# The closing norm of a two-layer decoder step, made inside the last iteration of its second FFN

**Trace summary.** How to read it: one execution, slowest core, us unless ns; L and a number is a source line. 1 busy time by engine, 2 the same in 40 slices (tenths; PEclk the granted TensorE clock), 3 DMA queues, 4 the chain that set the end, 5 groups by cost and what they waited for, 6 DMA issues and landing times. The chain is left out here.

```text
span 2569.6 us, 39663 instructions
## 1 busy us (share of the span) xinstructions
PE 2393.0 (93%) x14980; PEld 2061.4 (80%) x14980; DVE 1151.9 (45%) x2605; ACT 670.6 (26%) x1193; POOL 573.5 (22%) x404
## 2 busy tenths in 40 slices
PE   4889999999999998989969996698999999999997
PEld 3679999999999965366624443497999999999995
DVE  6664333333333352668835662415533333333336
ACT  2151111111111042567346671204211111111102
POOL 2203122211222005100045652210222112221111
PEclk8999999999999999989989998899999999999998
DMA  9712111011111034063130048501210111111101
GB/s 403 285 68 82 50 49 46 22 46 49 49 49 49 0 126 121 9 222 108 37 92 13 20 129 271 210 1 50 83 41 25 49 49 49 49 49 49 49 0 68
DMA packets 69172, 206.60 MB, mean 80 GB/s; under 512 B 9588, under 2 KB 31636, under 8 KB 56532
## 3 DMA queue, kind: packets, MB, share of 16 engines
q1 hardware_dynamic: 58992, 185.20, 20.1%
q0 software_dynamic: 6080, 15.19, 1.8%
q10 hardware_dynamic: 4004, 4.96, 0.6%
HBM read 188.52 MB, written 16.13 MB: 80 GB/s over the span
## 5 line engine op out<-in xcount | busy, mean ns | idle before, releaser
L748 PE MATMUL ps<-f_hhi,f_whi 128*128 128x352 f32 x2112 | 682.6, 323 | 3.6 <-DVE f_hlo L295 3.6
L749 PE MATMUL ps<-f_hhi,f_wlo 128*128 128x352 f32 x2112 | 676.8, 320 | 0.0
L750 PE MATMUL ps<-f_hlo,f_whi 128*128 128x352 f32 x2112 | 676.5, 320 | 0.0
L718 POOL TENSOR_TENSOR f_wlo<-f_raw,f_whi 128x2048 fp32r<-128x2048 f32 x62 | 285.2, 4602 | 1224.4 <-ACT f_whi L677 1040.8
L80 DVE SCALAR_TENSOR_TENSOR xT<-ps,mod,xT 128x352 f32<-128x352 f32 (+1 forms) x552 | 314.1, 572 | 206.5 <-PE ps L770 121.4
L748 PEld LDWEIGHTS ps<-f_hhi,f_whi 128*128 128x128 f32 x2112 | 396.0, 188 | 7.6 <-DVE f_hlo L295 6.5
L749 PEld LDWEIGHTS ps<-f_hhi,f_wlo 128*128 128x128 f32 x2112 | 397.0, 188 | 0.0
L750 PEld LDWEIGHTS ps<-f_hlo,f_whi 128*128 128x128 f32 x2112 | 395.7, 187 | 0.0
L768 PE MATMUL ps<-f_ahi,f_whi 128*128 128x352 f32 x1056 | 340.6, 323 | 0.0
L769 PE MATMUL ps<-f_ahi,f_wlo 128*128 128x352 f32 x1056 | 338.3, 320 | 0.0
L770 PE MATMUL ps<-f_alo,f_whi 128*128 128x352 f32 x1056 | 338.0, 320 | 0.0
(11 more groups left out here) (317 smaller groups left out, 2839.8 us busy)
## 6 DMA issues: line engine op xcount, KB each, us to landing
f_raw<-in_ffn SPq DMA_DIRECT2D x66, 1024.0 KB, 4.8
ada_raw<-in_ada SPq DMA_DIRECT2D x18, 2048.0 KB, 12.3
arena<-in_ckv SPq DMA_DIRECT2D x56, 256.0 KB, 3.2
xT<-in_ada SPq DMA_DIRECT2D x12, 1024.0 KB, 5.7
ai_w<-in_win SPq DMA_DIRECT2D x6, 1024.0 KB, 7.3
xT<-in_ckv SPq DMA_DIRECT2D x24, 256.0 KB, 2.7
xT<-in_xT SPq DMA_DIRECT2D x8, 528.0 KB, 7.7
x<-xT SPq DMA_DIRECT2D x8, 528.0 KB, 13.8
```

The source lines that it names most:

```text
L718: pool.tensor_tensor(wlo[:, a, :], raw[:, a % 2, :], whi[:, a, :].bitcast(F32), ALU.subtract).then_inc(w_lo, 1)
L748: pe.matmul(c.ps[:, bank, 0:CH], hi[:, k, side, :], hhi[:, k, col], start=(k == 0), stop=False)
L749: pe.matmul(c.ps[:, bank, 0:CH], lo[:, k, side, :], hhi[:, k, col], start=False, stop=False)
L750: last = pe.matmul(c.ps[:, bank, 0:CH], hi[:, k, side, :], hlo[:, k, col], start=False, stop=(k == KD - 1))
```

**Starting point.**

| what | value |
|---|---|
| median of 3 runs | 2565.94 us (2565.53 to 2567.43) |
| the profiled execution's own time | 2571.24 us |
| its span in the trace | 2569.6 us |
| TensorE busy | 2393.0 us (93%) |
| VectorE busy | 1151.9 us (45%) |
| ScalarE busy | 670.6 us (26%) |
| GpSimd busy | 573.5 us (22%) |
| mean granted TensorE clock | 0.974 |

**Computes.**

```python
def rmsnorm(x, g):
    xf = x.astype(jnp.float32)
    xf = xf * lax.rsqrt(jnp.mean(xf * xf, axis=-1, keepdims=True) + RMS_EPS)
    return xf.astype(x.dtype) * g

def run_trunk(...):
    for i in range(DEPTH):
        ...
        x = x + gt * swiglu(h, ffn_w_in[i], ffn_w_out[i])
    y = rmsnorm(x, final_g)
```

**Modification.** The phase behind the second FFN goes away, and its work is written into `ffn_phase` for the second layer. The last of the 11 iterations is taken out of the loops of TensorE and VectorE. In it ScalarE squares each tile of x once its residual is added, into a ring of four tiles that the FFN already has, and GpSimd adds the eight squares of a chunk one after the other. TensorE makes one product with ones a chunk: those of the first two chunks stand behind the third down tile of the chunk that follows, the last at the end. VectorE makes the first chunk's variance and reciprocal and the second chunk's variance between residuals; the rest stands behind the last residual. ScalarE instead of GpSimd multiplies the two tiles a chunk that GpSimd finishes by the norm's gain. The result is written over x, in `xT`, and stored from there. The square root's table is loaded ahead of the squares.

```diff
--- before.py
+++ after.py
@@ -642,7 +642,21 @@
         gate_ready, up_ready, down_ready = sem("gate_ready"), sem("up_ready"), sem("down_ready")
         silu_ready, gated, a_step, a_ready = sem("silu_ready"), sem("gated"), sem("a_step"), sem("a_ready")
         added, rstep = sem("added"), sem("rstep")
+        closing = layer == 1
+        BASE, PT = (N - 1) * GD, 2
+        DT = KD - PT
+        g0 = SUBS * MT + SUBS * KD + KD
+        csq_ready, csq_added, csum_ready = sem("csq_ready"), sem("csq_added"), sem("csum_ready")
+        cvar_ready, cstd_ready, crstd_ready = sem("cvar_ready"), sem("cstd_ready"), sem("crstd_ready")
+        xg_ready, y_dve, y_pool, y_out = sem("xg_ready"), sem("y_dve"), sem("y_pool"), sem("y_out")
         src = d.ffn[layer]
+
+        def cols(ch):
+            return slice(ch * CH, (ch + 1) * CH)
+
+        def csum(ch):
+            return c.ps[:, 6 + ch % 2, 0:CH]
+
         block = ctx.enter_context(nc.Block())
 
         FIRST = [(a, ch) for ch in range(NCH) for a in range(2)]
@@ -660,6 +674,15 @@
 
                     sp.wait_ge(w_lo, i * 3 + (3, 2, 4)[a])
                     sp.dma_start(raw[:, a % 2, :], src[bass.ds(i * 3 + 3 + a, 1)].rearrange("a p n -> (a p) n")).then_inc(raw_ready[a % 2], 16)
+            if closing:
+                for ch in range(NCH):
+                    for h in range(2):
+                        t = slice(DT * h // 2, DT * (h + 1) // 2)
+                        sp.wait_ge(y_dve, DT * ch + DT * (h + 1) // 2)
+                        sp.dma_start(d.o_yT[t, :, cols(ch)].rearrange("j p n -> p j n"), c.xT[:, t, cols(ch)]).then_inc(y_out, 16)
+                    sp.wait_ge(y_pool, PT * (ch + 1))
+                    sp.dma_start(d.o_yT[DT:KD, :, cols(ch)].rearrange("j p n -> p j n"), c.xT[:, DT:KD, cols(ch)]).then_inc(y_out, 16)
+                sp.wait_ge(y_out, 16 * 3 * NCH)
 
         def raw_count(a, i):
             return (i * 16 + 16) if a == 1 else (i * 32 + (16 if a == 0 else 32))
@@ -711,6 +734,34 @@
                 split_hi(2, i + 1)
             silus(0, 6, N - 1)
 
+            def close_square(ch, j):
+                n = KD * ch + j
+                act.wait_ge(added, BASE + n + 1)
+                if n < 4:
+                    act.wait_ge(gated, 6 * N)
+                else:
+                    act.wait_ge(csq_added, (KD - 1) * ((n - 4) // KD) + max((n - 4) % KD, 1))
+                act.activation(sg[:, n % 4, :], c.xT[:, j, cols(ch)], ACT.Square).then_inc(csq_ready, 1)
+
+            def close_std(ch):
+                act.wait_ge(cvar_ready, ch + 1)
+                act.activation(norm.rstd[:, cols(ch)], norm.rstd[:, cols(ch)], ACT.Sqrt).then_inc(cstd_ready, 1)
+
+            def close_gain(ch):
+                act.wait_ge(csq_ready, KD * (ch + 1))
+                for j in range(DT, KD):
+                    act.activation(c.xT[:, j, cols(ch)], c.xT[:, j, cols(ch)], ACT.Copy, scale=c.vec[:, g0 + j:g0 + j + 1]).then_inc(xg_ready, 1)
+
+            if closing:
+                act.activation(norm.hs[:, 0, 0:1], c.ones[:, 0:1], ACT.Sqrt)
+                for ch in range(NCH):
+                    for j in range(KD):
+                        close_square(ch, j)
+                        if ch and j == 2:
+                            close_std(ch - 1)
+                    close_gain(ch)
+                close_std(NCH - 1)
+
         @block.gpsimd
         def _(pool):
             def split_lo(a, n):
@@ -722,13 +773,27 @@
             with pool.Fori(1, N) as i:
                 for a in range(3):
                     split_lo(a, 3 * i + a)
+            if closing:
+                for ch in range(NCH):
+                    for j in range(1, KD):
+                        n = KD * ch + j
+                        pool.wait_ge(csq_ready, n + 1)
+                        if j > 1:
+                            pool.wait_ge(csq_added, (KD - 1) * ch + j - 1)
+                        first = sg[:, (n - 1) % 4, :] if j == 1 else norm.rstd[:, cols(ch)]
+                        pool.tensor_tensor(norm.rstd[:, cols(ch)], first, sg[:, n % 4, :], ALU.add).then_inc(csq_added, 1)
+                for ch in range(NCH):
+                    pool.wait_ge(crstd_ready, ch + 1)
+                    pool.wait_ge(xg_ready, PT * (ch + 1))
+                    for j in range(DT, KD):
+                        pool.tensor_tensor(c.xT[:, j, cols(ch)], c.xT[:, j, cols(ch)], norm.rstd[:, cols(ch)], ALU.mult).then_inc(y_pool, 1)
 
         @block.tensor
         def _(pe):
             for ch in range(NCH):
                 norm.pe_sums(pe, ch)
 
-            def iteration(i, first):
+            def iteration(i, first, final=False):
                 for n, (a, ch) in enumerate(FIRST if first else LATER):
                     pe.wait_ge(w_lo, 3 * i + (a + 1))
                     hi = whi[:, a, :].rearrange("p (k s m) -> p k s m", k=KD, s=2)
@@ -769,9 +834,21 @@
                             pe.matmul(c.ps[:, q % 6, 0:CH], lo[:, k, w], ahi[:, k, col], start=False, stop=False)
                             last = pe.matmul(c.ps[:, q % 6, 0:CH], hi[:, k, w], alo[:, k, col], start=False, stop=(k == 1))
                         last.then_inc(down_ready, 1)
+                        if final and ch and m == 2:
+                            close_sum(ch - 1)
+
+            def close_sum(ch):
+                pe.wait_ge(csq_added, (KD - 1) * (ch + 1))
+                if ch == 2:
+                    pe.wait_ge(cvar_ready, 1)
+                pe.matmul(csum(ch), c.ones[:, :], norm.rstd[:, cols(ch)], start=True, stop=True).then_inc(csum_ready, 1)
+
             iteration(0, True)
-            with pe.Fori(1, N) as i:
+            with pe.Fori(1, N - 1 if closing else N) as i:
                 iteration(i, False)
+            if closing:
+                iteration(N - 1, False, True)
+                close_sum(NCH - 1)
 
         @block.vector
         def _(dve):
@@ -788,9 +865,13 @@
                 if n >= 1:
                     dve.wait_ge(a_ready, i * 6 + n)
 
-            def residuals(i):
+            def residuals(i, final=False):
                 for ch in range(NCH):
                     for m in range(KD):
+                        if final and ch and m == 3:
+                            close_variance(ch - 1)
+                        if final and ch == 1 and m == 4:
+                            close_invert(0)
                         q = ch * KD + m
                         dve.wait_ge(down_ready, i * GD + (q + 1))
                         if q >= 1 and ch == 2:
@@ -824,11 +905,41 @@
             for n in range(2, 6):
                 gating(n, *FIRST[n], 0)
             residuals(0)
-            with dve.Fori(1, N) as i:
+
+            def close_variance(ch):
+                dve.wait_ge(csum_ready, ch + 1)
+                dve.tensor_scalar(norm.rstd[:, cols(ch)], csum(ch), 1.0 / D, EPS, ALU.mult, ALU.add).then_inc(cvar_ready, 1)
+
+            def close_invert(ch):
+                dve.wait_ge(cstd_ready, ch + 1)
+                dve.reciprocal(norm.rstd[:, cols(ch)], norm.rstd[:, cols(ch)]).then_inc(crstd_ready, 1)
+
+            def close_tiles(ch, first, last):
+                dve.wait_ge(crstd_ready, ch + 1)
+                for j in range(first, last):
+                    x = c.xT[:, j, cols(ch)]
+                    dve.scalar_tensor_tensor(out=x, in0=x, scalar=c.vec[:, g0 + j:g0 + j + 1], in1=norm.rstd[:, cols(ch)],
+                                             op0=ALU.mult, op1=ALU.mult).then_inc(y_dve, 1)
+
+            with dve.Fori(1, N - 1 if closing else N) as i:
                 for n, (a, ch) in enumerate(LATER):
                     gating(n, a, ch, i)
                 residuals(i)
-            dve.wait_ge(added, N * GD)
+            if closing:
+                for n, (a, ch) in enumerate(LATER):
+                    gating(n, a, ch, N - 1)
+                residuals(N - 1, True)
+                dve.wait_ge(added, N * GD)
+                close_invert(1)
+                close_tiles(0, 0, 2)
+                close_variance(2)
+                close_tiles(0, 2, 4)
+                close_invert(2)
+                close_tiles(0, 4, DT)
+                close_tiles(1, 0, DT)
+                close_tiles(2, 0, DT)
+            else:
+                dve.wait_ge(added, N * GD)
 
 
 def load_index_pages(eng, c, d, part, ready, first=0, last=PAGES):
@@ -2007,101 +2118,6 @@
             dve.wait_ge(added, 6 * NU)
 
 
-def final_phase(nc, c, d):
...
 def build(nc, d):
     with ExitStack() as ctx:
         sb = lambda n, s, dt=F32: ctx.enter_context(nc.sbuf_tensor(n, s, dt))
@@ -2167,7 +2183,6 @@
             output_projection_phase(nc, c, d)
         clear_sems()
         ffn_phase(nc, c, d, 1)
-        final_phase(nc, c, d)
 
 
 OUTS = {"o_yT": (KD, P, T), "o_pool_p": (KD, P, PST), "o_pool_s": (KD, P, NB, PST + NT),
```

**Forecast.** TensorE paces the last iteration, VectorE the work behind the last residual: 2.5 + 19.8 + 4.2 = 26.5 us replaces 35.4, 8.9 us less, 2557.0 us; plus 0.3 us for slowed residuals gives 2557.3 us, range 2554.0 to 2561.0 us.

**Outcome.** Change in run time: -0.27%.

| kernel | median (lowest to highest), runs |
|---|---|
| before | 2568.85 us (2565.53 to 2574.66), 11 |
| changed | 2560.81 us (2558.08 to 2564.75), 11 |

The changed kernel takes 0.9973 of the time before (95% interval 0.9963 to 0.9982): 4.6 to 9.5 us less, 6.9 us in the middle. The two medians lie 8.0 us apart; the text goes by the ratio and its interval. The median of before is 2.9 us above that of the three runs from which the prediction started.

What follows compares the result with a forecast made beforehand.

Steps and rivals of the forecast that it cites:

- a wait of VectorE goes away: Closing norm behind the last residual: VectorE idles 7.76 us before the first variance, then is busy nearly without a gap.
- That the sums leave TensorE: Last iteration and closing norm: 21 products with ones of some 0.77 us leave TensorE, and GpSimd adds tiles instead.
- should just keep up: GpSimd's 7 adds a chunk need 7.5 us, about eight down tiles, ending 1 to 2 us behind the last square.
- The feared 2 us an add: Rival: beside VectorE's residuals GpSimd's adds take about 2 us, TensorE waits, kernel about 2572 us; slower had chance 0.03.
- The last residual 2.5 us later: Last iteration of the second FFN: sums between down products and unabsorbed VectorE work delay the last residual by 2.5 us.
- two sums between the down products (1.5 us): Last iteration, TensorE: two products with ones stand between the down products and delay the last residual by 1.5 us.
- what VectorE cannot absorb of a reciprocal and the variances (1 us): Between residuals: variance and reciprocal of 2.35 us on VectorE are not all absorbed, 1 us.
- 0.3 us, kept apart: Last iteration: 0.3 us added for residuals slowed by GpSimd's steady reads of the same memory.
- 19.8 us from the last residual to the last tile: VectorE behind the last residual: two reciprocals, a variance and the tiles, with collisions with GpSimd, take 19.8 us.
- the last 14 tiles: VectorE behind the third reciprocal: 14 tiles at 0.75 us and half a microsecond for GpSimd collisions, 11.0 us.
- A tail of 4.2 us: From the last tile to the end of the span: it stays 4.2 us.

**Why the prediction was wrong in its terms and near in its sum.**

- **Main cause: a wait of VectorE goes away.** The forecast of 2557.3 us from 2565.94, 8.6 us less, had the cause right. Squares and sums used to stand behind the last residual, and VectorE idled 9.33 us there; now it idles 0.04 us. The stretch from the first residual of the last iteration to the end shrank from 57.91 to 50.17 us, 7.7 us, and the whole time to 0.9973 (0.9963 to 0.9982). With the squares held back until the last residual, and the sums, variances and reciprocals with them, the stretch took 64.6 us.
- **That the sums leave TensorE: right.** With TensorE summing each tile between the down products, and GpSimd adding nothing, the stretch took 56.1 us. Overlap alone is worth 1.8 us of the 7.7; the adds on GpSimd, on top of it, are worth the other 6.0. A product cost TensorE 0.59 us there, less than the 0.77 forecast.
- **GpSimd "should just keep up": right in its rate, not in effect.** GpSimd's adds took 0.94 us, starts 1.09 us apart when they followed each other, where 1.07 was forecast, and the last ended 1.0 us behind the last square, as forecast. The feared 2 us an add did not come. But TensorE waited 1.46 us for the second sum.
- **The last residual 2.5 us later: this step failed, it was 5.8 us.** Three terms were priced: two sums between the down products (1.5 us), what VectorE cannot absorb of a reciprocal and the variances (1 us), and 0.3 us, kept apart, for residuals slowed by GpSimd. The starts of the residuals give what each cost.
  - Around the two sums 2.9 us were lost: 1.2 for the two products at 0.59 us, and 1.7 that TensorE waited for GpSimd (0.23 and 1.46 us). The forecast had no term for that wait.
  - The reciprocal cost the residuals 0.05 us directly: five residuals behind it caught up. Its 2.3 us also came ahead of a square that GpSimd waited for, which by an estimate from the rows is what made the second sum late.
  - The narrow adds cost 2.9 us, ten times the 0.3 kept. The eight adds over the 32 sample columns, with two operands in SBUF, took 4.4 us in place of 1.5, as they waited for GpSimd's adds. With one operand in PSUM they took 0.19 us each beside the same adds, the last residual came 2.4 us earlier and the end 2.0.
- **19.8 us from the last residual to the last tile: also failed, it was 16.75.** The error is nearly all in the last 14 tiles, forecast at 11.0 us and measured at 8.26. The forecast took 0.75 us a tile from a row of six that lasted 4.50 us. That was a mean of two kinds, as these rows of the kernel before show (VectorE's timeline, three tiles beside GpSimd's multiplies and three without):

```profile
2545.43 3.02 DVE L2092 SCALAR_TENSOR_TENSOR fin_y<-xT,vec,fin_rstd 128x352 f32<-128x352 f32 x3
...
2548.80 1.56 DVE L2092 SCALAR_TENSOR_TENSOR fin_y<-xT,vec,fin_rstd 128x352 f32<-128x352 f32 x3
```

  A tile takes about 1.0 us beside GpSimd (0.83 in one pair of the changed kernel) and 0.5 alone. In the changed kernel GpSimd runs beside the last 14 for only 2.3 us, and the last 5.84 us hold 12 of them. These rows also had what the failed step needed: an instruction of VectorE with two SBUF operands is slowed by GpSimd, and the narrow add is one, though its columns are fewer.
- **A tail of 4.2 us: too short by 0.95.** Tiles now come every 0.5 us, and the stores of the last two chunks keep the DMA engines full to within about 1 us of the end. With the first chunk stored earlier the tail was still 4.98 us. With the squares held back the second chunk's stores were done 2.8 us before the last chunk's began, and the tail was 4.25 us with the same last store. So the longer tail goes with the second chunk's stores still in the queue, and not with the last store's own latency.
- **Why the sum came near.** 3.3 us too little for the residuals, 3.0 too much for what follows and 0.95 too little for the tail leave 1.2 us, 0.9 with the allowance of 0.3: 7.7 instead of 8.6. Two errors of 3 us cancelled. The median of 2560.81 us, 3.5 above the forecast, adds scatter: further runs of before had a median of 2568.85 us, 2.9 above the figure that the forecast started from.

**What to carry to other kernels.**

Before work is moved to GpSimd, list what VectorE does meanwhile by operands. An instruction with two SBUF operands can be held until GpSimd's ends, even a narrow one (0.81 us instead of 0.19 here), and moving one operand to PSUM avoided that. Take the idle time of the engine that ends last as the upper bound of what an overlap gains there (9.3 us here). For the work that moves ahead, ask who waits for its results: a reciprocal that is itself absorbed can still hold up the squares, the adds and the sum behind it. Split a mean duration by what ran beside it before multiplying it by a new count.

**What the runs showed of the hardware.**

- A VectorE add of 32 columns (0.19 us alone) took 0.81 us when it began 0.17 us behind a GpSimd add of 352 columns, and ended 0.04 us behind it. The product ahead of it, from PSUM, stayed at 0.18 us, and the reciprocal, with one SBUF input, took 2.35 us beside GpSimd as before.
- A float32 product with ones shows 0.86 us in the changed kernel's trace, and 0.75 us where TensorE sums every tile between the down products; there it put residuals 1.55 us apart instead of 0.955, so it cost 0.59 us.
- The last product with ones took 1.54 us instead of 0.86: TensorE had idled 5.04 us, and the granted clock from 2537.3 to 2539.0 us was 0.50, the lower of its two levels (1.2 GHz). It cost nothing, as VectorE took up the sum 0.8 us after it stood.
